# A two-layer hybrid decoder: when weight transfers are issued, against the transposes of a step

**Profile.** One profiled execution on the slowest core, in us unless ns is written; L12 is line 12 of the kernel. 1 busy time (PEld: TensorE's weight loads), 2 busy tenths in 40 slices (PEclk: granted clock), 3 DMA queues, 4 the chain that ended last, 5 costly groups with the idle time before them and its releaser, 6 DMA issues.

```text
span 2463.7 us, 66704 instructions; the slowest of 8 cores (2440.6 to 2463.7 us)
## 1 busy us (share of the span) xinstructions
PE 2235.9 (91%) x19856; PEld 1323.6 (54%) x19856; DVE 1613.7 (65%) x4488; ACT 1361.2 (55%) x2804; POOL 974.8 (40%) x1639
## 2 busy tenths in 40 slices
PE   2569999898988999999997899999999999999996
PEld 1234555455554555655564555566556665566653
DVE  0245566666766766777765776777777777677776
ACT  1234546455564565566554565566655666556663
POOL 1124343434433434434452344444444444444443
PEclk9778789999999999999998999999999999999998
DMA  9774435555454345353457544333433333434332
GB/s 163 120 121 83 99 83 110 98 95 117 83 108 95 90 107 102 85 103 90 92 144 224 144 96 93 82 80 95 90 99 74 88 94 90 98 71 89 97 82 75
DMA packets 409726, 249.40 MB, mean 101 GB/s; under 512 B 370080, under 2 KB 371232, under 8 KB 408736
## 3 DMA queue, kind: packets, MB, share of 16 engines
q1 hardware_dynamic: 394656, 193.23, 35.4%
q0 software_dynamic: 14720, 51.91, 11.2%
HBM read 158.03 MB, written 50.86 MB: 85 GB/s over the span
## 4 chain that ended last, share of the span: by engine, by line
PE 69%; DMA 13%; issue 5%; DVE 4%; POOL 4%; ACT 2%; SPq 1%; another core or an unknown queue 1%; DVEq 0%; POOLq 0%; ACTq 0%
PE R L254 26%; PE R L262 18%; PE R L344 16%; DMA OhT<-O 8%; DMA qaT<-xn 2%; PE M L286 2%; DMA Wout<-w_out 1%; PE M L301 1%; PE M L273 1%; PE M L303 1%; DMA xT<-xn 1%; PE M L314 1%; SPq L199 1%; POOL rsh L831 1%
## 5 line engine op out<-in xcount | busy, mean ns | idle before, releaser
L254 PE MATMUL R<-Win,xT 128*128 128x512 bf16 (+1 forms) x4608 | 1010.1, 375 | 28.1 <-DMA Win<-w_in 28.1
L254 PEld LDWEIGHTS R<-Win,xT 128*128 128x128 bf16 x4608 | 441.5, 99 | 511.6 <-issue 97.4
L262 PE MATMUL R<-xT,Win 128*128 128x128 bf16 x8192 | 497.4, 221 | 45.8 <-DMA xT<-xn 42.8
L262 PEld LDWEIGHTS R<-xT,Win 128*128 128x128 bf16 x8192 | 467.9, 99 | 64.7 <-issue 63.2
L763 POOL TENSOR_TENSOR qt<-qs,Qb 128x256 bf16<-128x256 f32 x128 | 87.8, 686 | 716.8 <-ACT Qb L518 716.7
L344 PE MATMUL R<-Wout,OhT 128*128 128x512 bf16 x1024 | 274.8, 406 | 79.3 <-DMA OhT<-O 79.3
L344 PE MATMUL R<-Wout,OaT 128*128 128x512 bf16 x1024 | 253.4, 392 | 11.7 <-DVE Wout L548 11.7
L648 DVE TENSOR_TENSOR_SCAN Gb<-scm,Gb 128x520 f32<-128x520 bf16 x128 | 159.0, 1242 | 150.3 <-ACT Gb L507 150.3
L606 DVE TENSOR_TENSOR PTr<-PTr,prv 128x512 bf16<-128x512 bf16 x240 | 96.0, 421 | 226.3 <-ACT PTr L493 222.5
L473 ACT ACTIVATE Qb<-M 128x512 f32<-128x512 f32 x128 | 76.4, 597 | 257.1 <-PE M L329 242.2
L344 PEld LDWEIGHTS R<-Wout,OhT 128*128 128x128 bf16 x1024 | 98.1, 102 | 219.1 <-issue 131.1
(11 more groups left out here) (93 smaller groups left out, 3432.8 us busy)
## 6 DMA issues: line engine op xcount, KB each, us to landing
xt<-x SPq DMA_DIRECT2D x64, 512.0 KB, 4.3
xr<-x SPq DMA_DIRECT2D x64, 512.0 KB, 3.7
x<-xr SPq DMA_DIRECT2D x32, 512.0 KB, 3.2
out<-xr SPq DMA_DIRECT2D x32, 512.0 KB, 3.1
w<-w_in POOLq DMA_DIRECT2D x16, 800.0 KB, 8.9
Win<-w_in POOLq DMA_DIRECT2D x6, 2048.0 KB, 60.6
Win<-w POOLq DMA_DIRECT2D x6, 2048.0 KB, 15.6
Wout<-w_out POOLq DMA_DIRECT2D x1, 4096.0 KB, 36.1
```

What stands on the lines that cost most here:

```text
L254: mm = e.matmul(P_[:, 0:n], lhsT=xT[:, c, :], rhs=Win[:, c, c0:c0 + n], start=(c == 0), stop=(c == 7))
L262: mm = e.matmul(P_[:, a * 128:(a + 1) * 128], lhsT=Win[:, c, c0 + a * 128:c0 + (a + 1) * 128], rhs=xT[:, c, :], start=(c == 0), stop=(c == 7))
```

**Timings so far.**

| what | value |
|---|---|
| time, median of 3 runs | 2458.53 us |
| profiled execution, its time and span | 2465.3 us, 2463.7 us |
| TensorE matmuls busy | 2235.9 us (91%) |
| VectorE, ScalarE, GpSimd busy | 65%, 55%, 40% |
| TensorE idle before matmuls on OhT (L344), for its transpose | 79.3 us |
| cast w<-w_in: count, size, median issue to landing | 16, 800 KB, 8.9 us |
| OhT transpose: landing, median and longest | 3.1, 28.2 us |
| TensorE idle for masked weights in tile 0 (L303) | 5.14 us |
| transpose of OhT in the step with the cast at 634.08: issued | 635.33 us |

**Reference program.**

```python
def hybrid_layer(x, w_in, w_out, g_pre, g_post, lb, g_head, sinks):
    h = rms_norm(x, g_pre)
    proj = jnp.einsum('bsd,de->bse', h, w_in)              # 1024 -> 6400
    q_h, f_h, i_h, z_h, q_a, k_a, v_a, z_a = jnp.split(proj, SPLIT_POINTS, axis=-1)
    o_h = hgrn2(q_h, f_h, i_h, lb)                         # gated recurrence, chunks of 64, 8 heads of 128
    o_h = rms_norm(o_h, g_head).reshape(B, S, HG_WIDTH).astype(z_h.dtype) * jax.nn.silu(z_h)
    q_a = rotary(q_a.reshape(B, S, ATT_HEADS, ATT_HEAD_DIM), pos)
    k_a = rotary(k_a.reshape(B, S, ATT_KV_HEADS, ATT_HEAD_DIM), pos)
    o_a = sliding_window_attention(q_a, k_a, v_a, sinks).astype(z_a.dtype) * jax.nn.silu(z_a)
    y = jnp.einsum('bse,ed->bsd', jnp.concatenate([o_h, o_a], axis=-1), w_out)   # 2048 -> 1024
    return x + rms_norm(y, g_post)
# two layers; x is (16, 2048, 1024) float32
```

**Modification.** The cast of layer 1's weights is issued at the end of the GpSimd step, behind a wait for the next tile's xT transpose, and no longer in its middle. Wout is loaded in four pieces of 256 columns, in layer 0 directly behind the loads of Win and in layer 1 where the whole was loaded. In tile 0 TensorE makes the scores of the attention ahead of the values and output gates, and ScalarE makes logs, softmax weights and decays ahead of its evictions of V and gh. In later tiles one score product (qk_prev(g, 0)) comes behind the last projection.

```diff
+        PIECES = [dict({n: 1 for n in GROUPS}, o=4), dict({n: 1 for n in GROUPS}, o=4)]
 # TensorE
-                if m >= 0:
+                if m >= 1:
                     qk_cur(m, 1)
...
                     tokens_out(g, 8, CZA + 512, 512, p_za)
+                    if g == 0:
+                        qk_cur(g, 0)
+                        qk_cur(g, 1)
...
                     tokens_out(g, 11, CZH, 512, p_zh)
+                    tokens_out(g, 12, CZH + 512, 512, p_zh)
                     if later(g):
                         qk_prev(g, 0)
-                    tokens_out(g, 12, CZH + 512, 512, p_zh)
...
-                elif g < N:
-                    qk_cur(g, 0)
-                    if later(g):
-                        qk_prev(g, 1)
-                else:
+                elif m >= 0:
 # ScalarE
-                if g < N:
+                def values_and_output_gates():
                     for h in range(2):
                         e.wait_ge(p_v, 2 * g + h + 1)
...
+                if 0 < g < N:
+                    values_and_output_gates()
                 if g < N:
                     if later(g):
                         weights_prev(0)
...
                     decays(1)
                     weights_cur(1)
+                if g == 0:
+                    values_and_output_gates()
 # VectorE, fold_out
-                e.wait_ge(d_w[l]["o"], 16)
+                e.wait_ge(d_w[l]["o"], 16 * PIECES[l]["o"])
 # GpSimd
+            def out_weights(l, src):
+                for c0 in range(0, D, 256):
+                    e.dma_start(out=Wout[:, :, c0:c0 + 256], in_=src[:, c0:c0 + 256].rearrange("(c p) n -> p c n", p=128)).then_inc(d_w[l]["o"], 16)
...
                 cast_in(name, Win[:, :, c0:c0 + n], d_w[0][name])
+            out_weights(0, w_out[0])
...
-                if g == 1:
-                    e.wait_ge(d_xT, 16 * 2)
-                    e.dma_start(out=Wout[:], in_=w_out[0].rearrange("(c p) n -> p c n", p=128)).then_inc(d_w[0]["o"], 16)
...
-                if g < NT - 1 and NL > 1:
...
...
                 if m == NT - 1 and NL > 1:
                     e.wait_ge(p_y, 2 * NT)
-                    e.dma_start(out=Wout[:], in_=wo2.rearrange("(c p) n -> p c n", p=128)).then_inc(d_w[1]["o"], 16)
+                    out_weights(1, wo2)
+                if g < NT - 1 and NL > 1:
+                    e.wait_ge(d_xT, 16 * (g + 2))
+                    per = -(-24 // (NT - 2))
+                    for k in range(max(0, (g - 1) * per), min(24, g * per)):
+                        if k < 16:
+                            e.dma_start(out=w2[k * 64:(k + 1) * 64, :], in_=w_in[1, k * 64:(k + 1) * 64, :]).then_inc(d_cast, 16)
+                        else:
+                            r = slice((k - 16) * 256, (k - 15) * 256)
+                            e.dma_start(out=wo2[r, :], in_=w_out[1, r, :]).then_inc(d_cast, 16)
                 if g < N:
                     queries(g, 0)
                     queries(g, 1)
```

More of the change, by code:

```diff
@@ L355, in pe @@
                     if new:
-                        e.wait_ge(d_w[l]["f"], 16)
+                        e.wait_ge(d_w[l]["f"], 16 * PIECES[l]["f"])
                     channels_out(g, 0, CF, p_f)
-                if m >= 0:
+                if m >= 1:
                     qk_cur(m, 1)
@@ L362, in pe @@
                     if new:
-                        e.wait_ge(d_w[l]["q"], 16)
+                        e.wait_ge(d_w[l]["q"], 16 * PIECES[l]["q"])
                     channels_out(g, 2, CQ, p_q)
@@ L373, in pe @@
                     if new:
-                        e.wait_ge(d_w[l]["qa"], 16)
+                        e.wait_ge(d_w[l]["qa"], 16 * PIECES[l]["qa"])
                     tokens_out(g, 4, CQA, 512, p_qa)
@@ L377, in pe @@
                     if new:
-                        e.wait_ge(d_w[l]["kv"], 16)
+                        e.wait_ge(d_w[l]["kv"], 16 * PIECES[l]["kv"])
                     tokens_out(g, 6, CKV, 256, p_kv)
@@ L384, in pe @@
                     if new:
-                        e.wait_ge(d_w[l]["za"], 16)
+                        e.wait_ge(d_w[l]["za"], 16 * PIECES[l]["za"])
                     tokens_out(g, 7, CZA, 512, p_za)
@@ L391, in pe @@
                     tokens_out(g, 8, CZA + 512, 512, p_za)
+                    if g == 0:
+                        qk_cur(g, 0)
+                        qk_cur(g, 1)
                     if new:
-                        e.wait_ge(d_w[l]["v"], 16)
+                        e.wait_ge(d_w[l]["v"], 16 * PIECES[l]["v"])
                     tokens_out(g, 9, CV, 512, p_v)
@@ L396, in pe @@
                     if new:
-                        e.wait_ge(d_w[l]["zh"], 16)
+                        e.wait_ge(d_w[l]["zh"], 16 * PIECES[l]["zh"])
                     tokens_out(g, 11, CZH, 512, p_zh)
+                    tokens_out(g, 12, CZH + 512, 512, p_zh)
                     if later(g):
                         qk_prev(g, 0)
-                    tokens_out(g, 12, CZH + 512, 512, p_zh)
                 if m >= 0:
```

**After the run.** The kernel now needs 4.9% less time.

The kernel became faster: 2346.69 us against 2461.34 us (medians), a ratio of 0.951 with a 95% interval of 0.946 to 0.957. The profiled execution took 2336.3 us against 2465.3 us.

A forecast was written before the change was run, and what follows sets the result against it. TensorE, busy for 91% of the span, was taken to set the pace. From 2458.5 us, 88 us for the casts and 15 us for the start were subtracted, giving near 2355 us, between 2330 and 2388.

The forecast's parts named there:

- The casts' price: Tiles with a cast: 91 us extra, 4 us a tile; moving the casts gives nearly all back, say 88 us.
- a cast must wait for the last transpose: End of GpSimd's step: cast issued after the last transpose, some 7 us later, lands in 8.9 us, before the next transpose.
- The forecast's way to a slower kernel: Moved casts hit key transposes, 4 us a tile; early output weights hold tile 1's first transpose 28 us; slower 0.03.
- The start: Tiles 0 and 1: waits for output weights and mask (5.1 us) go, transposes slow under load; 15 us of some 30.
- The output weights in four pieces at the layer boundary: Layer boundary: the split of the output weights counted as zero.

**Why the prediction was nearly right, and the term it left out.**

**The main cause.** In steps 1 to 24 the kernel sent a cast of the next layer's weights through DRAM about 1 us ahead of the transpose of OhT, the input of the step's last matmuls, and the transpose landed only when the cast was through (OhT at 644.1 us behind a cast that landed at 643.2 us, and 0.8 to 2.4 us behind it in every step). TensorE stood still 63.8 us in 21 of these 24 steps, and behind 13 of the 21 waits it ran in part or wholly at the lower clock level (eight matmuls in 2.42 to 3.57 us, not 1.89 us). With the casts moved to the end of the step, and nothing else, the kernel took 2380.58 us against 2462.95 us: 82 of the 115 us that the whole change gave (2461.34 to 2346.69 us).

**The casts' price, forecast 88 us: right in mechanism, close in size.** The forecast took the spacing of OhT's transposes in steps with and without a cast. In the traces the 23 steps lost 85.5 us with the casts alone moved; timed, it is 82 us, with an interval of 70 to 91 us (0.963 to 0.972 of 2463 us). The forecast read the spacing on the slowest core, 912.5 us for 23 steps, where the mean over the cores is 897.6 us; that made the term a little large. Counting the extra time of the steps was the right reading: of the idle time that the profile names, 79.3 us, 11.4 us are at the layer boundary and 4.1 us at the end, which stayed, and it lacks the slow matmuls behind the waits, which went.

**That a cast must wait for the last transpose: not needed.** The forecast held the wait for harmless, and it is, but the gain does not hang on it: without it the kernel took 2339.95 us, against 2346.69 us with it. All that it spared was one wait of 3.80 us for the next tile's xT, in a step in which the cast without it slipped 0.2 us ahead of that transpose. With the casts at the start of the step and no wait the ratio to the kernel before was 0.970 (0.966 to 0.974), at the end of the step 0.967 (0.963 to 0.972), which is the same within the intervals. What counts here is that no cast gets ahead of OhT's transpose or in among its packets. The forecast's way to a slower kernel, near 2475 us by a sum that it does not give, was that the casts would hold the transposes of the keys as they held OhT. It did not come. At the end of the step a cast had landed before the next transpose, that of the keys, was issued in 20 of 24 steps, and at most 2.2 us later in the other four, and TensorE waited for the keys in none. At the start of the step they did hold others (OaT landed 8.0 and 9.3 us after its issue, where 3.1 us is the median of the kernel before), but these had slack: it cost TensorE 6 us for the keys in two steps and no more.

**The start, forecast 15 us: right in size, as far as is known.** With the start alone (the output weights sent for early, scores and decays ahead in tile 0) the kernel took 2450.04 us in the one execution that can be compared, the cores 12 us less in the mean, and OhT of step 2 was sent 14.4 us earlier; with the whole change it is 15.8 us. As forecast, the waits of tile 1 for qaT and the output weights (24.4 us) went down to 2.14 us, that for the mask in tile 0 (5.14 us) went, and part came back on the transposes of tiles 0 and 1: 10.67 us for xT of tile 1 and 10.14 us for kT in tile 0.

**The output weights in four pieces at the layer boundary, forecast at zero: nothing speaks against it.** The four steps there take 169.6 us, before 168.7 us, in the mean over the cores; single cores lie between 165 and 177 us with either kernel. No run changed this alone.

**The step that failed: the score product that moved behind the last projection got no price.** In later tiles the product of queries and previous keys now comes behind the projection that it stood ahead of. The diff has it, and the sum does not. Ahead of the projection it made the projection late for ScalarE (1.56 us of idle time and not 1.13 us), the softmax weights behind came late, and TensorE waited for them in 28 of layer 1's 30 steps (7.9 us in all); in 7 of the 30 the product also waited for its own input qaT (4.8 us in all). Moved alone it made the kernel 20 us faster (2442.92 against 2462.95 us), and all of the 16.6 us that layer 1's 30 steps lost. These waits stood in the profile of the kernel before, and the forecast looked at layer 0's casts alone. The three parts alone, 82, 20 and some 12 us, make up the 115 us; by the ratios they are 80, 22 and some 12 us, of 120 us. That 2355 us came so near to 2347 us is in part luck: the casts were priced 6 us and the start some 3 us too high, which made up for half of the 20 us that were left out.

On the queues, the Trainium skill, "DMA: Bandwidth & Descriptors", section "SWDGE vs HWDGE vs iDMA", has it that casts can be issued by GpSimd only and the plain transposes by SyncE or ScalarE only. By the same section of the Trainium skill the two feed different queues of the same DMA engines, which take turns between them and change only at the end of a packet. The trace agrees, and separate queues protect nothing: in the 5 us from 635 us on, the cast's queue moved 32 packets of 25.6 KB and the transposes' queue 16 of 256 bytes. With turns that unequal a transpose of about a thousand packets, 3.1 us by itself, ends just behind the cast: at 644.1 us behind 643.2 us, and with half of each cast left in place at 628.5 us behind 627.4 us. No run changed the size of the packets, so this account rests on the traces.

**What to carry to other kernels.**

Before a bulk transfer is placed, list a step's small transfers by their slack, and keep the bulk one away from the issue of the one without any; where else it goes made little difference here, with a wait ahead of it or without. Look at the packets of both: a few large ones ahead of many small ones let nothing pass. Price such a conflict by the spacing of steps with and without it, not by the idle time that the profile names, since that leaves out the slow clock behind many of the waits. And price every moved line of a diff, also the smallest: here one pair of matmuls ahead of a projection that another engine waited for cost half a microsecond in every step.

**What the runs showed of the hardware that was not expected.**

- A transpose on SyncE's queue that is issued 0.4 to 3.6 us behind a cast on GpSimd's lands 0.7 to 2.8 us after the cast, in every such step that was looked at: OhT behind whole casts, OhT behind half ones, OaT with the cast at the start of the step (24, 24 and 22 steps). By itself it takes 3.1 us (median).
- The length of the issue does not tell this. OhT's was 4.04 us behind a cast 1.25 us ahead and OaT's 6.29 us behind one 0.72 us ahead; with the cast 0.36 us ahead (664.31 and 664.67 us) OaT's issue stayed at 1.23 us, and it still took 8.0 us to land.
- A cast issued 1.3 us or more behind xT's transpose left it at 3.0 to 5.4 us to landing in 22 steps. It is no safe distance: with the casts at the start of the step a transpose of knat issued 1.84 us ahead of the cast (245.08 and 246.92 us) landed only after 10.4 us.
- A cast of half the bytes took 6.6 us to land (median) and the whole one 8.9 us, so halving it saved 2.3 us, about one packet of 2.5 us for each DMA engine, and not half.
